# Two transformer blocks on eight cores: modulation sums, convolution taps, low parts of the weights, norms and the form of the own-token products redesigned together

## The chip, the cores and the metric

One Trainium2 chip, 8 cores, one launch. Every core runs the same program on its own copy of the inputs; what differs is a few constants (which 64 tokens are its own, and its retention decays). The metric is the device time in microseconds of the slowest core. Lower is better.

## What is computed

x is 512 tokens by 1024 channels, all in float32. A first block of two layers (a gated convolution, a pooling mixer) is followed by a second block (attention, retention, gating, FFN). Cut to what matters:

```python
# first block, layers 0 and 1
sh, sc, gt = split(silu(c) @ w_mod[i] + b_mod[i], 3)          # 3 x 1024 each
h = rms(x) * norm_g[i] * (1 + sc) + sh
# layer 0
a, b, g = split(h @ cv_w_in, 3)                               # 1024 -> 3 x 1024
y = conv1d_depthwise(a * sigmoid(b), cv_dw, width=31) + cv_db
o = (silu(layernorm(y)) * silu(g)) @ cv_w_out
# layer 1
v, g = split(h @ pl_w_in, 2)
y = per_group(window_mean(v, 2|4|8|16) - v) @ w_grp * scale
o = (y * silu(g)) @ pl_w_out
x = x + gt * o                                                # both layers

# second block
shift1, scale1, gate1, shift2, scale2, gate2 = split(silu(c_2) @ w_ada + b_ada, 6)
hmix = rmsnorm(x) * g_norm1 * (1 + scale1) + shift1
sb_q, sb_k, sb_v, r_q, r_k, r_v, r_g, br = split(hmix @ w_in, ...)   # 1024 -> 11264
o_sb  = stick_breaking_attention(sb_q, sb_k, sb_v)            # 16 heads of 64
o_ret = silu(r_g) * head_rms(retention(rotary(r_q), rotary(r_k), r_v))   # 4 heads
merged = sigmoid(br0) * (o_sb @ w_proj_sb) + sigmoid(br1) * (o_ret @ w_proj_ret)
x = x + gate1 * (merged @ w_out)
a, u = split(hffn @ w_ffn_in, 2)                              # 1024 -> 2 x 2816
x = x + gate2 * ((silu(a) * u) @ w_ffn_out)
return rmsnorm(x) * g_final
```

## The kernel before

Activations are kept transposed: 128 channels on the partitions, 8 blocks of channels, tokens along the free axis. Each core reads all weights itself and exchanges nothing with the others. It computes the first block in full, for all 512 tokens; in the second it computes attention's keys and values and retention's keys for all tokens (kinds sk, sv, rk: 12 "wide" tiles) and everything else for its own 64 tokens only ("own" tiles).

Weights come as a stream of 123 tiles of 1 MB (1024 rows by 256 output columns) on SP's queue into 12 raw slots (`w_raw`). Tiles 0 to 11 are the convolution's input, 12 to 15 its output, 16 to 23 the pooling's input, 24 the groups, 25 to 28 the pooling's output. `N_SB` = 29 is the first tile of the second block: 12 wide and 82 own tiles. The order of work in the second block is a list written out by hand, `PLAN`.

A product in float32 is made of three in the faster format fp32r (`three`, L574 to L576): high part by high, high by low, low by high. So each weight tile is split. The high part `w_hi` is a copy with rounding, by ACT (L1005, L1166) and, in the second block, for two of eight blocks of rows by DVE (L1733). The low part `w_lo` is raw minus high, by DVE (L1388, L1735), and for three or four of the eight blocks by POOL (`low_rest`, L534). Activations get their low part on DVE (`h_lo`, L1397, L1430). Each tile on 512 tokens is 48 matmuls of 512 columns.

The own tiles turn the product round: 128 stationary columns hold the high and the low part of the 64 tokens side by side (`h_both`), and the weights, high and low, stream past them: 16 matmuls of 256 columns per tile (`own_tile`, L772). The four partial products are added and turned back by two small matmuls against a constant `fold` (L754), after ACT copied the sums out of PSUM (`y_copy`, L1200).

The 12 x 1024 values of modulation come from 96 chunks of 512 KB. The first 16 (for the first norm) are loaded into buffers that the convolution uses later, multiplied and added on DVE (L1502, L1506); the other 80 are loaded on POOL's own DMA queue (L527) and multiplied and added by POOL (L557, L559, L562). PE sums each result over the partitions with a column of ones (`mod_sum`, L631).

The convolution has four steps of two channel blocks. Each follows the tiles that make its a, b and g. Of the 31 taps, 6 run on PE as products with diagonal matrices (L684), 25 on DVE: one multiply-add of 128 x 512 per tap and block (L1529 for the first, then L1534). `SPLIT_TAPS` says between which taps DVE makes low parts of the tiles that PE wants next. The two sums are joined in L1565. A norm takes squares on ACT, their mean over channels by PE with a matrix `mean_m`, the root on ACT, and then two passes per block on DVE (L1436, L1430); it begins when the last output tile of the layer before is added to x. POOL's program is one list: the low parts of the first tiles, then per chunk load, multiply, add, and after every second chunk a low part, then low parts to the end.

## Time and profile before

| | |
|---|---|
| median of 2 runs | 1140.29 us (1137.43 to 1143.15) |
| profiled execution, its own time | 1146.98 us |
| its span | 1145.1 us (slowest core, 3; the cores lie between 1121.2 and 1145.1) |
| mean granted TensorE clock of the cores | 0.843 to 0.884 |
| weights and modulation read per core | 182.16 MB, 159 GB/s over the span |

All rows further down are from this one execution. A line names the engine, the source line as L and its number, the operation, and the buffers it writes and reads; numbers are microseconds unless marked ns. PEld is TensorE's loading of stationary weights, which runs beside its matmuls.

### The profile page before, as it was taken

How to read it: one execution, taken by the hardware profiler on the slowest of the kernel's cores; microseconds unless marked ns; L12 is line 12 of the kernel's file. 1: busy time of each engine (PE TensorE's matmuls, PEld its weight loads, DVE VectorE, ACT ScalarE, POOL GpSimd, SP SyncE). 2: the span in 40 equal slices, each digit the busy share in tenths (PEclk: the TensorE clock that was granted, in tenths of full speed). 3: DMA queues.
4: the chain of work that ended last, by engine and by line, in shares of the span. 5: the costliest groups of instructions: out<-in, count | busy, mean ns of one | idle time of the engine just before them, and what ended most of it. 6: DMA issues, size and time to landing. Idle time of an engine off the chain costs nothing.

```text
span 1145.1 us, 12375 instructions; the slowest of 8 cores (1121.2 to 1145.1 us)
## 1 busy us (share of the span) xinstructions
PE 940.4 (82%) x4708; PEld 780.8 (68%) x4708; DVE 873.5 (76%) x893; ACT 392.3 (34%) x519; POOL 748.4 (65%) x481
## 2 busy tenths in 40 slices
PE   3479997685956979789996899999999897677775
PEld 1467656272624757678884899999788897677765
DVE  3769999999987588951748654646668858879997
ACT  2232130310024332222422333534424355446553
POOL 0358776769988998951899259424434657748885
PEclk9687877776857989877887768999899798869999
DMA  9733413233552544443453655434443799658840
GB/s 294 245 89 114 147 50 97 60 87 94 145 149 84 155 163 129 147 128 108 131 178 97 221 160 171 152 144 147 147 154 141 249 321 341 222 190 272 305 159 10
DMA packets 32603, 183.23 MB, mean 160 GB/s; under 512 B 3616, under 2 KB 3872, under 8 KB 17184
## 3 DMA queue, kind: packets, MB, share of 16 engines
q1 hardware_dynamic: 19440, 134.98, 35.4%
q0 software_dynamic: 11520, 41.95, 12.1%
q10 hardware_dynamic: 1584, 5.51, 1.5%
q8 instruction: 38, 0.62, 0.2%
q14 instruction: 21, 0.17, 0.1%
HBM read 182.16 MB, written 0.26 MB: 159 GB/s over the span
## 4 chain that ended last, share of the span: by engine, by line
DVE 48%; PE 40%; issue 6%; ACT 3%; DMA 2%; ACTq 0%; POOLq 0%; DVEq 0%
DVE y_sb L1534 18%; PE ps L574 8%; PE ps L575 8%; PE ps L576 8%; DVE w_lo L1735 5%; PE ps L772 5%; DVE w_lo L1388 3%; DVE w_hi L1733 3%; DMA gs_sb<-mod_stream 2%; DVE h_lo L1430 2%; DVE sa L1436 2%; PE at_ps L631 2%; DVE f_both L1397 2%; PE at_ps L576 1%; PE at_ps L575 1%
## 5 line engine op out<-in xcount | busy, mean ns | idle before, releaser
L534 POOL TENSOR_TENSOR w_lo<-w_raw,w_hi 128x768 fp32r<-128x768 f32 (+2 forms) x96 | 300.7, 3132 | 255.4 <-DVE w_hi L1733 95.7
L574 PE MATMUL ps<-h_hi,w_hi 128*128 128x512 f32 x576 | 254.2, 441 | 82.9 <-DVE h_lo L1430 30.5
L575 PE MATMUL ps<-h_lo,w_hi 128*128 128x512 f32 x576 | 248.1, 431 | 0.0
L576 PE MATMUL ps<-h_hi,w_lo 128*128 128x512 f32 x576 | 246.5, 428 | 0.0
L562 POOL TENSOR_TENSOR mod_acc<-mod_acc,mod_chunk 128x512 f32<-128x512 f32 x140 | 233.3, 1666 | 11.7
L1534 DVE SCALAR_TENSOR_TENSOR y_sb<-ypad,cols,y_sb 128x512 f32<-128x512 f32 x192 | 214.4, 1191 | 0.0
L574 PEld LDWEIGHTS ps<-h_hi,w_hi 128*128 128x128 f32 x576 | 123.5, 214 | 125.0 <-issue 75.0
L559 POOL TENSOR_SCALAR mod_chunk<-mod_chunk,csil 128x512 f32<-128x512 f32 x140 | 148.8, 1063 | 18.9 <-DMA mod_chunk<-mod_stream 16.7
L1166 ACT ACTIVATE w_hi<-w_raw 128x1536 fp32r<-128x1536 f32 (+2 forms) x92 | 138.0, 1500 | 51.8 <-PE ps L576 25.3
L1735 DVE TENSOR_TENSOR w_lo<-w_raw,w_hi 128x1280 fp32r<-128x1280 f32 (+2 forms) x92 | 141.8, 1544 | 16.7 <-ACT w_hi L1166 16.6
L576 PEld LDWEIGHTS ps<-h_hi,w_lo 128*128 128x128 f32 x576 | 123.5, 214 | 27.3
L575 PEld LDWEIGHTS ps<-h_lo,w_hi 128*128 128x128 f32 x576 | 123.8, 215 | 24.4 <-issue 0.3
L772 PE MATMUL ps<-w_hi,h_both 128*128 128x256 f32 x368 | 98.9, 303 | 20.8 <-POOL w_lo L534 17.4
L1388 DVE TENSOR_TENSOR w_lo<-w_raw,w_hi 128x2048 fp32r<-128x2048 f32 (+1 forms) x29 | 67.0, 2312 | 42.9 <-ACT w_hi L1005 42.9
L772 PE MATMUL ps<-w_lo,h_both 128*128 128x256 f32 x368 | 96.5, 297 | 0.0
L772 PEld LDWEIGHTS ps<-w_hi,h_both 128*128 128x128 f32 x368 | 75.7, 206 | 23.3 <-issue 23.2
L1733 DVE CAST w_hi<-w_raw 128x512 fp32r<-128x512 f32 x84 | 79.7, 949 | 2.2 <-PE ps L772 2.1
L772 PEld LDWEIGHTS ps<-w_lo,h_both 128*128 128x128 f32 x368 | 75.8, 206 | 0.1
L1005 ACT ACTIVATE w_hi<-w_raw 128x2048 fp32r<-128x2048 f32 x29 | 55.3, 1907 | 45.2 <-PE ps L576 45.2
L557 POOL TENSOR_SCALAR mod_acc<-mod_chunk,csil 128x512 f32<-128x512 f32 x20 | 18.9, 945 | 74.5 <-PE at_ps L631 70.1
L527 POOL DMA_DIRECT2D mod_chunk<-mod_stream x80 | 48.8, 610 | 26.5 <-POOL mod_acc L562 20.2
L684 PE MATMUL at_ps<-ypad,diag 128*128 128x512 f32 x96 | 54.1, 732 | 6.8 <-DVE ypad L1549 6.8
(246 smaller groups left out, 1608.1 us busy)
## 6 DMA issues: line engine op xcount, KB each, us to landing
w_raw<-w_stream SPq DMA_DIRECT2D x119, 1024.0 KB, 6.6
mod_chunk<-mod_stream POOLq DMA_DIRECT2D x80, 512.0 KB, 4.5
w_raw<-w_stream SPq DMA_DIRECT2D x4, 768.0 KB, 5.6
y_sb<-mod_stream ACTq DMA_DIRECT2D x4, 512.0 KB, 13.6
x_sb<-x_t SPq DMA_DIRECT2D x1, 2048.0 KB, 15.6
gs_sb<-mod_stream ACTq DMA_DIRECT2D x4, 512.0 KB, 21.1
y_sb<-mod_stream SPq DMA_DIRECT2D x4, 512.0 KB, 15.5
gs_sb<-mod_stream SPq DMA_DIRECT2D x4, 512.0 KB, 11.0
```

The costliest lines, as they stand in the source:

```text
L534: nc.gpsimd.tensor_tensor(w_lo_at[part][:, rest], w_raw_at[slot][:, rest], w_hi_at[part][:, rest].bitcast(F32), ALU.subtract).then_inc(w_l ...
L559: nc.gpsimd.tensor_scalar(part, part, scalar, 1.0, ALU.mult, ALU.mult).then_inc(mod_step, 1)
L562: nc.gpsimd.tensor_tensor(acc, acc, part, ALU.add).then_inc(mod_step, 1)
L574: nc.tensor.matmul(out_ap, a_hi, b_hi, start=start, stop=False, skip_group_check=True)
L575: nc.tensor.matmul(out_ap, a_hi, b_lo, start=False, stop=False, skip_group_check=True)
L576: last = nc.tensor.matmul(out_ap, a_lo, b_hi, start=False, stop=stop, skip_group_check=True)
L772: last = nc.tensor.matmul(own_ps[bank], both[:, src0 + k, :], w[:, k, :], start=is_first(item) and k == ks[0] and part == 0, stop=is_last( ...
L1166: nc.scalar.activation(w_hi_at[part_slot(n)][:, 0:kb], w_raw_at[slot][:, 0:kb], ACT.Copy).then_inc(w_hi_done, 1)
L1388: nc.vector.tensor_tensor(w_lo[:, slot, 0:kb], w_raw[:, slot, 0:kb], w_hi[:, slot, 0:kb].bitcast(F32), ALU.subtract).then_inc(w_lo_done, 1)
L1534: nc.vector.scalar_tensor_tensor(y_sb[:, k, :], src[:, t:t + T], cols[:, w + t:w + t + 1], y_sb[:, k, :], ALU.mult, ALU.add).then_inc(conv ...
L1733: nc.vector.tensor_copy(w_hi_at[part][:, rest], w_raw_at[slot][:, rest]).then_inc(w_hi_rest, 1)
L1735: nc.vector.tensor_tensor(w_lo_at[part][:, 0:kb], w_raw_at[slot][:, 0:kb], w_hi_at[part][:, 0:kb].bitcast(F32), ALU.subtract).then_inc(w_l ...
```

## The change

1. *Modulation.* POOL's multiply and add is gone, and DVE's for the first four groups. For the first ten groups each chunk of 512 KB is used on PE as it lands: four matmuls per chunk, each with 32 stationary columns and 256 moving ones, into four different strips of 32 partitions (`mod_step`, L757). `csil` holds silu(c) in one column between zeros, so that a shifted window puts each group's sums on a row of its own; DVE copies them out, and PE adds the four strips and turns them. The other groups are summed by DVE in passes of 128 x 1024 (`late`), placed between the wide tiles, from 56 chunks that POOL's queue loads. x is loaded ahead of the first chunks.
2. *Convolution.* 4 taps on PE instead of 6, the first on ACT, 26 on DVE in one go (L1891) with no splits among them.
3. *Low parts.* For tiles 3 to 11 ACT writes the rounded tile with its sign turned (minus the high part) into `w_lo`, besides the high part itself into `w_hi`. A DMA on POOL's queue then adds the raw tile to `w_lo` (L611), which leaves raw minus high there. PE runs the products with the low part last (`tile_lows_last`, L669, L676). The other tiles before the second block and the wide ones are split by ACT and DVE alone.
4. *Norms by halves.* The last output tile of each layer is computed for 256 tokens and then the other 256 (`last_tile`), with squares, statistics and low parts of the first half beside the second, and the next tile begins on the first half (`tile_by_halves`).
5. *Own tokens without splits.* `own_item` (L1021) multiplies raw float32 weights with float32 activations: 64 stationary columns (the tokens), and the weight tile is now 512 output columns by 4 blocks of rows; its two column halves go one after the other into partitions 0 to 63 and 64 to 127 of one PSUM bank: 8 matmuls of 256 columns per 1 MB. The turn back is two transposes (L988). The own tokens' activations are picked out of x by DVE instead of by matmuls. `ffa` and `ffu` are one item `ff` now.
6. *Buffers.* 17 raw slots instead of 12, opened one after another as the other buffers come free. POOL computes nothing any more.

Rows per engine in the program: PE 4025 before and 2476 after, DVE 584 and 369, ACT 388 and 261, POOL 482 and 12, SP 93 and 129.

```diff
-PE_TAPS = (6, 6, 6, 6)
-SPLIT_TAPS = ((8, 16), (8, 16), (8, 16), (8, 16))
-CONV_STEPS = [2 * (CONV_W - n + 1) for n in PE_TAPS]
+PE_TAPS = (4, 4, 4, 4)
+CONV_STEPS = [2 * (CONV_W - n) for n in PE_TAPS]
...
-RAW_SLOTS = 12
-ONCE = 10
+RAW_SLOTS = 17
+FIRST_SLOTS = (2, 1, 3, 4, 0, 5, 6)
...
+DMA_LOW = tuple(range(N_CONV + 3, N_CONV + 12))
...
-            def low_rest(n):
-                part, slot = part_slot(n), raw_slot(n)
-                rest = slice(dve_blocks(n), tile_blocks(n))
-                high_done(pool, n)
-                nc.gpsimd.tensor_tensor(w_lo_at[part][:, rest], w_raw_at[slot][:, rest], w_hi_at[part][:, rest].bitcast(F32),
-                                        ALU.subtract).then_inc(w_lo_rest, 1)
...
-                for b in range(2):
-                    kb = 2 * q + b
-                    col = kb + (0 if r < 2 else 8)
-                    part, scalar = mod_chunk[:, c % 2, b], csil[:, col:col + 1]
-                    if kb == 0:
-                        nc.gpsimd.tensor_scalar(acc, part, scalar, 1.0, ALU.mult, ALU.mult).then_inc(mod_step, 1)
-                    else:
-                        nc.gpsimd.tensor_scalar(part, part, scalar, 1.0, ALU.mult, ALU.mult).then_inc(mod_step, 1)
-                        pool.wait_ge(mod_step, steps_after(c) - 2 * (1 - b) - 1)
-                        nc.gpsimd.tensor_tensor(acc, acc, part, ALU.add).then_inc(mod_step, 1)
-                if c % 2 == 1 and shared[0] < N_SHARED:
-                    low_rest(shared.pop(0))
...
+            for i, n in enumerate(DMA_LOW):
+                pool.wait_ge(w_negated, i + 1)
+                pool.dma_start(w_lo[:, n % 2].bitcast(F32), w_raw[:, n % 2], accum_op=ALU.add).then_inc(lo_added[n % 2], 16)
+            for c in range(N_EARLY, N_CHUNKS):
+                slot = (c - N_FIRST) % CHUNK_RING
+                if c >= N_EARLY + CHUNK_RING:
+                    pool.wait_ge(late_step, c - CHUNK_RING - N_EARLY + 1)
+                else:
+                    pool.wait_ge(mod_read, N_EARLY)
+                pool.dma_start(mod_chunk[:, slot], mod_stream[c // MOD_CHUNKS, c % MOD_CHUNKS]).then_inc(late_in[slot], 16)
...
+            def tile_lows_last(n, quarter, src_hi=h_hi, src_lo=h_lo):
+                bank, slot = out_bank(n), n % 2
+                high_done(pe, n)
+                steps = [(m, k) for m in range(2) for k in range(KB)]
+                for i, (m, k) in enumerate(steps):
+                    if i in (6, 12):
+                        quarter()
+                    c = slice(P * m, P * m + P)
+                    for part in (src_hi, src_lo):
+                        nc.tensor.matmul(ps[:, bank, m, :], w_hi[:, slot, k, c], part[:, k, :], start=k == 0 and part is src_hi, stop=False,
+                                         skip_group_check=True)
+                split_done(pe, n)
+                for i, (m, k) in enumerate(steps):
+                    if i == 4:
+                        quarter()
+                    c = slice(P * m, P * m + P)
+                    last = nc.tensor.matmul(ps[:, bank, m, :], w_lo[:, slot, k, c], src_hi[:, k, :], start=False, stop=k == KB - 1,
+                                            skip_group_check=True)
+                last.then_inc(tile_done, 1)
+                quarter(True)
...
+                for h in range(2):
+                    for m in range(2):
+                        c = slice(P * m, P * m + P)
+                        for k in range(KB):
+                            three(last_out(n, h)[m], w_hi[:, n % 2, k, c], w_lo[:, n % 2, k, c], src_hi[:, k, HALF[h]], src_lo[:, k, HALF[h]],
+                                  k == 0, k == KB - 1, (tile_done if h and m else half_ready) if k == KB - 1 else None)
+                        if h == 1 and m == 0:
+                            stat_of_half(u, n, 0)
...
-                    last = nc.tensor.matmul(at_ps[:, bank, i:i + 1], mod_acc[:, P * b:P * (b + 1)],
-                                            ones_c[:, 0:1], start=True, stop=True, skip_group_check=True)
...
+                at = PAD_C - (g - first)
+                for b in range(2):
+                    for half in range(2):
+                        t = 32 * (2 * b + half)
+                        last = nc.tensor.matmul(at_ps[t:t + 32, 3, 0:TILE_W], csil[:, 2 * q + b, at:at + 32],
+                                                chunk[:, b, TILE_W * half:TILE_W * half + TILE_W], start=begin, stop=end,
+                                                skip_group_check=True)
+                last.then_inc(mod_read, 1)
...
-                    for part, w in enumerate(parts_of(n)):
-                        last = nc.tensor.matmul(own_ps[bank], both[:, src0 + k, :], w[:, k, :],
-                                                start=is_first(item) and k == ks[0] and part == 0,
-                                                stop=is_last(item) and k == ks[-1] and part == 1, skip_group_check=True)
-                last.then_inc(tile_done, 1)
...
+                for part in range(2):
+                    n = TILE_NO[item] + part
+                    pe.wait_ge(w_landed[raw_slot(n)], 16 * RAW_USE[n])
+                    blocks_here = own_blocks(item, part)
+                    for kk in range(blocks_here):
+                        k = OWN_KB * part + kk
+                        if ready is not None:
+                            came, count, step = ready
+                            if k % step == 0:
+                                pe.wait_ge(came, count + (src0 + k) // step + 1)
+                        first = is_first(item) and k == 0
+                        final = is_last(item) and part == 1 and kk == blocks_here - 1
+                        for ab in range(2):
+                            r = slice(OWN * ab, OWN * ab + OWN)
+                            last = nc.tensor.matmul(own_ps[bank][r, :], src[:, src0 + k, :],
+                                                    raw_own[raw_slot(n)][:, kk, TILE_W * ab:TILE_W * ab + TILE_W],
+                                                    start=first, stop=final, skip_group_check=True)
+                    last.then_inc(tile_done, 1)
+            def first_value_highs():
...
+                if n in DMA_LOW:
+                    nc.scalar.activation(w_lo[:, slot], w_raw[:, slot], ACT.Copy, scale=-1.0).then_inc(w_negated, 1)
...
+                        nc.vector.scalar_tensor_tensor(mod_acc[:, :], chunk, vec, mod_acc[:, :], ALU.mult,
+                                                       ALU.add).then_inc(late_step, 1)
...
-                        if t == 0:
-                            nc.vector.tensor_scalar(y_sb[:, k, :], src[:, 0:T], cols[:, w:w + 1], cols[:, db:db + 1],
-                                                    ALU.mult, ALU.add).then_inc(conv_step, 1)
+                        if t == 1:
+                            dve.wait_ge(first_tap, 2 * j + m + 1)
```

What the rewriting moves, at three places. First DVE, in the first of the convolution's four steps, from the padded product `ypad` to the joined sum; L1549, L1529, L1534 and L1565 before have L1907, L1891 and L1915 as their counterparts. Before:

```order
L1549 TENSOR_TENSOR ypad<-sa 128x512 [waits sig_ready,a_copied,tile_done]
L1549 TENSOR_TENSOR ypad<-sa 128x512
L1388 TENSOR_TENSOR w_lo<-w_raw,w_hi 128x1024 [waits w_hi_done]
L1529 TENSOR_SCALAR y_sb<-ypad,cols 128x512 [waits y_ready]
L1529 TENSOR_SCALAR y_sb<-ypad,cols 128x512
L1534 SCALAR_TENSOR_TENSOR y_sb<-ypad,cols,y_sb 128x512 [waits conv_step] x14
L1388 TENSOR_TENSOR w_lo<-w_raw,w_hi 128x1024 [waits w_hi_done,tile_done]
L1534 SCALAR_TENSOR_TENSOR y_sb<-ypad,cols,y_sb 128x512 [waits conv_step] x16
L1388 TENSOR_TENSOR w_lo<-w_raw,w_hi 128x1024 [waits w_hi_done,tile_done]
L1534 SCALAR_TENSOR_TENSOR y_sb<-ypad,cols,y_sb 128x512 [waits conv_step] x18
L1565 TENSOR_TENSOR y_sb<-at_ps,y_sb 128x512 [waits conv_step,pe_taps_done] x2
```

And the same piece of DVE's program in the changed kernel:

```order
L1907 TENSOR_TENSOR ypad<-sa 128x512 [waits sig_ready,a_copied,tile_done]
L1907 TENSOR_TENSOR ypad<-sa 128x512
L1891 SCALAR_TENSOR_TENSOR y_sb<-ypad,cols,y_sb 128x512 [waits first_tap,y_ready]
L1891 SCALAR_TENSOR_TENSOR y_sb<-ypad,cols,y_sb 128x512 [waits first_tap]
L1891 SCALAR_TENSOR_TENSOR y_sb<-ypad,cols,y_sb 128x512 [waits conv_step] x50
L1915 TENSOR_TENSOR y_sb<-at_ps,y_sb 128x512 [waits conv_step,pe_taps_done] x2
```

The three low parts are gone from between the taps, and 52 multiply-adds stand in a row; the first tap's product, which ACT makes now, is waited for as `first_tap`.

Second PE, in the convolution, where one tile ends, a step's taps on PE follow and the next tile begins. Before:

```order
L575 MATMUL ps<-h_lo,w_hi 128x512
L576 MATMUL ps<-h_hi,w_lo 128x512
L684 MATMUL at_ps<-ypad,diag 128x512 [waits conv_step,diag_ready,y_ready]
L684 MATMUL at_ps<-ypad,diag 128x512 x11
L631 MATMUL at_ps<-ones_c,mod_acc 128x1 [waits mod_step,mods_ready]
L631 MATMUL at_ps<-ones_c,mod_acc 128x1 x7
L574 MATMUL ps<-h_hi,w_hi 128x512 [waits w_lo_rest_done,w_lo_done,w_hi_done]
```

In the changed kernel:

```order
L676 MATMUL ps<-h_hi,w_lo 128x512 [waits w_lo_added_1,w_hi_done]
L676 MATMUL ps<-h_hi,w_lo 128x512 x3
L757 MATMUL at_ps<-early_chunk_69,csil 32x256 [waits mod_chunk_loaded_4]
L757 MATMUL at_ps<-early_chunk_69,csil 32x256 x3
L676 MATMUL ps<-h_hi,w_lo 128x512 x12
L757 MATMUL at_ps<-mod_chunk,csil 32x256 [waits mod_chunk_loaded_0]
L757 MATMUL at_ps<-mod_chunk,csil 32x256 x3
L899 MATMUL at_ps<-ypad,diag 128x512 [waits conv_step,diag_ready,y_ready]
L899 MATMUL at_ps<-ypad,diag 128x512 x7
L669 MATMUL ps<-h_hi,w_hi 128x512 [waits w_hi_done]
```

The products with the low part, which stood third of every three, stand at the tile's end behind a wait for the accumulating DMA (`w_lo_added_1`); chunks of the modulation stand among them, taps are 8 instead of 12, and the next tile waits for its high part alone.

Third PE, in the FFN's first layer, between two units of 256 output columns. Before:

```order
L754 MATMUL at_ps<-own_const,y_copy 128x64 [waits y_taken,y_copied]
L754 MATMUL at_ps<-own_const,y_copy 128x64
L772 MATMUL ps<-w_hi,h_both 128x256 [waits w_lo_rest_done,w_lo_done,y_copied,w_hi_rest_done,w_hi_done]
L772 MATMUL ps<-w_lo,h_both 128x256
L772 MATMUL ps<-w_hi,h_both 128x256
```

In the changed kernel, where a unit is two tiles and 512 output columns:

```order
L988 MATMUL at_ps<-eye_r,y_copy 128x128 [waits mods_ready,y_taken,y_copied]
L988 MATMUL at_ps<-eye_r,y_copy 128x128
L1021 MATMUL ps<-w_raw_136,h_own 64x256 [waits w_landed_12,y_copied]
L1021 MATMUL ps<-w_raw_136,h_own 64x256 x7
L1021 MATMUL ps<-w_raw_137,h_own 64x256 [waits w_landed_13]
L1021 MATMUL ps<-w_raw_137,h_own 64x256 x7
```

PE waits for the landed tile itself where it waited for four parts of a split, and a tile is 8 rows of 64 stationary columns for 16 of 128.

## Rows read from the trace of the kernel before

**Rows 1.** The page, part 1: busy time, share of the span, instructions by engine.

```profile
PE 940.4 (82%) x4708; PEld 780.8 (68%) x4708; DVE 873.5 (76%) x893; ACT 392.3 (34%) x519; POOL 748.4 (65%) x481
```

**Rows 2.** The page, part 2: GB/s in 40 slices of 28.6 us.

```profile
GB/s 294 245 89 114 147 50 97 60 87 94 145 149 84 155 163 129 147 128 108 131 178 97 221 160 171 152 144 147 147 154 141 249 321 341 222 190 272 305 159 10
```

**Rows 3.** The page, part 4: the chain that ended last, by engine and line.

```profile
DVE 48%; PE 40%; issue 6%; ACT 3%; DMA 2%; ACTq 0%; POOLq 0%; DVEq 0%
DVE y_sb L1534 18%; PE ps L574 8%; PE ps L575 8%; PE ps L576 8%; DVE w_lo L1735 5%; PE ps L772 5%; DVE w_lo L1388 3%; DVE w_hi L1733 3%; DMA gs_sb<-mod_stream 2%; DVE h_lo L1430 2%; DVE sa L1436 2%; PE at_ps L631 2%; DVE f_both L1397 2%; PE at_ps L576 1%; PE at_ps L575 1%
```

**Rows 4.** Stages: us, busy us (instructions) by engine; granted clock, DMA share, GB/s.

```profile
0.00:83.00 83.00, 44.32 (x146) 31.54 (x147) 48.54 (x60) 22.86 (x28) 22.90 (x20) 0.82 0.66 205
83.00:330.00 247.00, 198.40 (x605) 136.43 (x604) 246.15 (x227) 45.38 (x71) 193.50 (x139) 0.75 0.35 102
330.00:438.00 108.00, 84.88 (x314) 59.18 (x313) 80.36 (x73) 37.97 (x50) 95.33 (x81) 0.85 0.44 137
438.00:534.00 96.00, 86.08 (x338) 70.17 (x337) 60.12 (x61) 25.89 (x23) 60.02 (x47) 0.86 0.44 137
534.00:615.00 81.00, 73.68 (x281) 60.41 (x280) 47.44 (x47) 26.21 (x35) 67.86 (x60) 0.77 0.44 143
615.00:937.00 322.00, 305.05 (x1959) 281.98 (x1959) 206.69 (x239) 125.95 (x159) 159.34 (x86) 0.88 0.52 175
937.00:1104.00 167.00, 122.68 (x884) 117.75 (x882) 149.24 (x154) 92.53 (x134) 122.15 (x42) 0.90 0.78 268
1104.00:1145.00 41.00, 25.28 (x192) 23.39 (x192) 34.95 (x36) 15.52 (x21) 27.26 (x10) 0.98 0.03 12
```

**Rows 5.** Timelines of ACT and PE in the FFN: start, length, instruction [idle before].

```profile
1040.61 0.38 ACT L1200 ACTIVATE y_copy<-ps 128x256 f32<-128x256 f32 x1 [1.32 <-PE ps L772]
...
1047.57 0.38 ACT L1200 ACTIVATE y_copy<-ps 128x256 f32<-128x256 f32 x1 [1.44 <-PE ps L772]
...
1046.90 0.28 PE L772 MATMUL ps<-w_hi,h_both 128*128 128x256 f32 x1
1047.02 0.28 PE L772 MATMUL ps<-w_lo,h_both 128*128 128x256 f32 x1
```

**Rows 6.** Timelines of DVE and POOL at two places of the convolution.

```profile
243.19 12.01 DVE L1534 SCALAR_TENSOR_TENSOR y_sb<-ypad,cols,y_sb 128x512 f32<-128x512 f32 x18
...
245.83 11.60 POOL L534 TENSOR_TENSOR w_lo<-w_raw,w_hi 128x1024 fp32r<-128x1024 f32 x1 [9.55 <-ACT w_hi L1005]
...
317.03 11.70 DVE L1534 SCALAR_TENSOR_TENSOR y_sb<-ypad,cols,y_sb 128x512 f32<-128x512 f32 x9
...
318.24 1.12 POOL L559 TENSOR_SCALAR mod_chunk<-mod_chunk,csil 128x512 f32<-128x512 f32 x1
```

**Rows 7.** Groups by line: count | busy us, mean ns | idle before.

```profile
L1534 DVE SCALAR_TENSOR_TENSOR y_sb<-ypad,cols,y_sb 128x512 f32<-128x512 f32 x192 | 214.4, 1191 | 0.0
...
L772 PEld LDWEIGHTS ps<-w_hi,h_both 128*128 128x128 f32 x368 | 75.7, 206 | 23.3 <-issue 23.2
```

**Rows 8.** The first 45 us, columns as in rows 4; landing times of L527's loads.

```profile
0.00:45.00 45.00, 14.24 (x33) 8.04 (x34) 19.22 (x30) 12.91 (x18) 4.79 (x6) 0.84 0.96 304
...
DMA to landing us min/median/max: 3.7/4.5/8.6
```

**Rows 9.** Timeline of PE in the convolution.

```profile
110.75 0.43 PE L574 MATMUL ps<-h_hi,w_hi 128*128 128x512 f32 x1
111.01 0.43 PE L575 MATMUL ps<-h_lo,w_hi 128*128 128x512 f32 x1
...
111.54 12.77 PE L684 MATMUL at_ps<-ypad,diag 128*128 128x512 f32 x24
```

**Rows 10.** The chain through the convolution's norm, and PE's first matmul of block two.

```profile
361.26 1.69 DVE h_lo L1397
...
364.65 1.67 DVE h_lo L1397
...
614.65 0.77 PE L574 MATMUL ps<-h_hi,w_hi 128*128 128x512 f32 x1 [7.32 <-DVE h_lo L1430]
```

1672 lines of the change are left out of this document (923 added, 749 removed).

## Prediction

> **What bounds the kernel now.** I read the page from its top. Part 1 says that no engine is full: PE 82%, DVE 76%, POOL 65% [rows 1]. The slices show the queues at 50 to 180 GB/s for most of the time, where they reach 341 when pressed [rows 2]. The chain that ended last is 48% DVE and 40% PE, and its largest line is the convolution's multiply-add, L1534, with 18% of the span [rows 3]. So the answer hangs on stages, and I cut the span into eight of them [rows 4], at these points: 83 us, the first gated product; 330, the last convolution sum; 438, the first pooling tile; 534, the last of the pooling tiles; 615, the first matmul of the second block; 937, the retention's values; 1104, the last of the FFN's first layer. In 83 to 330 DVE is busy for 246 of 247 us: DVE bounds. From 376 on PE is nearly full, with holes at each norm. In 615 to 937 PE is busy for 305 of 322 us: PE bounds. In 937 to 1104 PE is busy for 123 of 167 us and DVE for 149: there each 1 MB of weights costs 3.4 us (ACT's copies of two units lie 6.96 us, two tiles, apart), which DVE and POOL take to split it [rows 5].
>
> One thing is behind much of it. The reader is to look at the same DVE instruction twice [rows 6]. From 243.2 to 255.2 us 18 steps of L1534 take 12.01 us, 0.667 us each, and the one POOL instruction beside them, which begins at 245.8, lasts 11.6 us though its like take 3: it stands still. From 317.0 on, with POOL's short modulation steps getting through, nine steps take 11.70 us, 1.30 us each. Over the line the mean is 1.19 us [rows 7]. DVE and POOL hold each other up. The Trainium skill, page "SBUF — State Buffer", section "Who interferes with whom", says that the two share a port pair under an exclusive lock.
>
> **Part by part.** Sums are made against this execution: 1145.1 us of span, 1147.0 in all, 0.6% above the median of 1140.3.
>
> *Head, 0 to 83 us.* Both mods and x are needed before any tile. Before, DVE sums them in two halves of 4 MB, and the second half waits for slot reuse; the products come at 83 us. Now x comes first, and each of 16 chunks goes to PE as it lands. In front of the last chunk lie 12.5 MB; at 304 GB/s [rows 8] that is 41 us, with latency 45. Then turn, gain, scale, split of two blocks (6 us), and the last 24 matmuls of the two first tiles (9 us): 60, and the product at 61. PE has 22 us of tiles there in 25 us, so it may be late: 58 to 70.
>
> *Convolution, 83 to 330.* It loses all of POOL's work (mods 140 + 140 + 20 steps, low parts), and DVE loses the splits of nine tiles. DVE now does 26 steps x 2 per block: 52 x 0.667 = 34.7, four other passes 2.6, semaphores 1.5, so 38.8, times four 155 us. PE: matmuls of 512 columns start 0.26 us apart in this stage [rows 9], those of 256 columns 0.12 us apart where the granted clock is near full [rows 5], so a tile of 48 costs 12.6 or 11.5 us; a full-fp32 one costs 1.06 us (12 of two records each in 12.77 [rows 9]). Nine tiles 113, 32 taps 34, eight sums 8.5, 24 mod chunks. Per chunk four matmuls of 32 columns by 256: no row shows a matmul on part of the array. Bounds: side by side they cost one, half of 1.06 = 0.53 us; one after another 2.1. I take the first, since the four write different partitions and use different columns of the array: 13 us. Laid out in order, PE ends tile 3 at +27, taps of block 1 at +74, tile 7 at +103, tile 9 at +149, six sums and tile 10 at +168, two sums at +170. So PE is last, not DVE at +156: 170 us for 247.
>
> The low parts of nine tiles come by a negated copy (ACT, 1.9 us as its other copies), then an accumulating DMA. The nearest row is the 512 KB load from POOL's queue, 4.5 us to landing, beside the same DVE steps [rows 8]. Twice the bytes, in SBUF: I bound it by 5 us and by twice the worst load, 18. PE asks for it two thirds into the tile, some 21 us after the slot came free, and ACT's chain takes 4. I take 8, hidden. Behind the waiting DMA on POOL's queue stand only the 56 late chunks, which DVE wants a hundred microseconds later. The page named above (section "A bandwidth-pool intuition that's wrong") warns that a DMA issued from GpSimd waits for descriptors while DVE holds the shared ports; by that it would land late here, and it is a rival below.
>
> *Norms and first out projection, 330 to 438.* Per block DVE now needs three passes of 0.65 us against some 1.1 before, 3.39 us from one block's low part to the next [rows 10]: centring 5, statistics 5, root and tables 4, eight blocks 18, sums 2 = 34 against 46. Three tiles 35. Norm by halves: statistics of the first half run during the last tile, so the hole before the second block's first matmul (7.3 us [rows 10]) is 4, and the next tile is paced by DVE at 15. Total 88 for 108.
>
> *Pooling tiles, 438 to 534.* DVE, without POOL, needs about 11 us per pair against 12.6 of PE: PE bounds, 7 x 12.6 = 88 for 96. *Group and second out projection, to 615:* 28 + 38 + 4 = 70 for 81.
>
> *Wide part, 615 to 937.* Twelve wide tiles unchanged, 138 us at 11.5. The 28 own tiles (1 MB each) change form: from 16 matmuls of 256 columns at 0.12 us = 1.9 us [rows 5] to eight full-fp32 ones with 64 stationary columns. Alone each costs half of the tap's 1.06, 0.53 us, or 0.43 to 0.48 where the clock is near full. Bounds as for the mods: pairs side by side 1.7 us per tile, one after another 4.3. I take side by side with some load of weights showing, 2.2. The Trainium skill, "TensorEngine Tiling (Array Packing)", section "Theoretical Speedup", gives up to 2x for a side of 64 or less, and its "Key Properties" a drain at each change of mode; no row here shows either. Sum: 138 + 28 x 2.2 = 62, attention 27, retention scores, turns and mixing 23, unit turns and mods 12 = 262. The same count of before gives 268, and 322 were measured, so the count misses a sixth; hidden stalls shrink with DVE's load, I take 38: 300. DVE's new work there (24 late steps of 1.2 us, from the 1024-column pass) is 29 of 300 us and lies beside PE.
>
> *Second part, 937 to 1145.* No splits, so no 3.4 us per tile. 54 tiles x 2.2 = 119, and holes at the heads' norms, the two drains, the second norm and the end (a norm's chain of some nine small steps at 1 us, twice, and two drains of 4: 26): 145. The transfers: 54 MB at the 341 GB/s that a slice reaches [rows 2] are 3.1 us each. Seventeen slots allow some 14 MB ahead, since the last 30 us before this part take no weights; 40 x 3.1 = 124 plus the end's 15. So queue and PE end together: 145 for 208, bounds 135 and 185.
>
> *Sum:* 61 + 170 + 88 + 88 + 70 + 300 + 145 = 922 of span, 924 in all, less 0.6%: 918 us. Before: 1140.
>
> **Rivals.**
> 1. *Narrow matmuls don't run side by side.* For: no row shows that they do. Against: nothing but the different partitions. Own tiles +1.9 us x 82 = 156; 40 chunks x 1.6 = 64. 918 + 220 = 1138, no change.
> 2. *The other side: side by side is denied and the weight loads show too.* Each full-fp32 matmul has two loads of about 0.2 us [rows 7]; 656 matmuls x 0.4 = 262 more: 1400, slower. Against: before, such loads hide behind matmuls. It decides from the point where an own tile costs over 2.2 + (1163 - 918) / 82 = 5.2 us, with rival 1's chunks less.
> 3. *The accumulating DMAs land late* (the page's rule above: DVE's back-to-back steps starve POOL). At 18 us each PE waits 5 us in each of nine tiles and refills slip: +50, 968. For: the lock that rows 6 show. Against: POOL's loads landed in 4.5 us, worst 8.6, in the same stage [rows 8].
> 4. *DVE's slowness isn't POOL's doing.* 208 x (1.19 - 0.667) = 109, less the 15 that PE hides, +95: 1013. Against: rows 6.
> 5. *The change doesn't do what it says in the end part:* slots open late, 7 MB ahead: 47 x 3.5 = 163 + 15, +33: 951.
>
> **How the numbers follow.** Forecast 0.80, rival 1 0.06, rival 2 0.02, rival 3 0.06, rival 4 0.03, rival 5 0.03. A measurement of this kernel can tell about 2% from no change. Faster by over 2%: all but rivals 1 and 2, 0.92. Same: 0.06. Slower: 0.02. For the range: the stage sums can each be off by 5 to 10% in either direction, most of all the wide part (262 to 322) and the convolution (155 if DVE ends last, 190 if PE's granted clock stays at the 0.75 that rows 4 show there): 855 to 985 holds the forecast and rivals 3 and 5; rivals 1, 2 and 4 stay outside with 0.11.
>
> **What would show it.** Right: L1891, the step's new line, at 0.65 to 0.70 us; first product near 61 us, last convolution sum near 231, first wide matmul near 480, retention values near 777; own tiles at 2.2 us where the queue is ahead; POOL's page line without compute. Step by step it is wrong if PE rows in the convolution wait for `lo_added`, if 64-column matmuls start over 0.4 us apart and not in pairs, if the wide part keeps its 322 us, or if PE waits for w_raw in the last 145 us. The forecast as a whole falls if the own tile costs 4 us or more.

## The result, and the profile after

The changed kernel takes 820.06 us (median of 9 runs, 818.97 to 821.28) where the kernel before, on the same chips, takes 1139.47 us: 0.720 of the time, 95% interval 0.7187 to 0.7213. Some executions, of whatever kernel, have cores with a lower clock and end later; such a run is called slow here and left out of the medians of the changed kernel (one of 831.85 us) and of the experiments. Forecast were 918 us with a range of 855 to 985. The direction was right and the size was not: the time lies 35 us below the range.

The page of the profiled execution (819.03 us, span 817.2), parts 1, 2 and 4, answers to [rows 1 to 3]:

```profile
PE 784.0 (96%) x4796; PEld 591.0 (72%) x4796; DVE 475.8 (58%) x691; ACT 267.5 (33%) x373; POOL 38.4 (5%) x72
...
PEclk9999999999999999999999999999999999999997
...
PE 66%; DVE 21%; DMA 6%; ACT 3%; issue 2%; SPq 1%; DVEq 0%; ACTq 0%
```

PE went from 82% to 96%, POOL from 65% to 5%, DVE from 874 us to 476. The second line, the tenths of the granted clock in 40 slices, is the one I had not counted on: TensorE's granted clock is full (1.00 in the rows below, 2.4 GHz) nearly throughout. Over the eight cores it is 0.988 to 0.998 here, and 0.976 to 0.998 in the nine timed runs; of before it was 0.843 to 0.884.

The same stages, cut at the same events, as in [rows 4] (us, busy us and instructions of PE, its weight loads, DVE, ACT, POOL; granted clock, DMA share, GB/s):

```profile
0.00:64.00 64.00, 52.12 (x296) 31.34 (x297) 24.17 (x44) 23.83 (x32) 0.90 (x7) 0.97 0.92 282
64.00:213.00 149.00, 147.97 (x693) 96.29 (x692) 147.13 (x223) 59.39 (x73) 9.50 (x12) 1.00 0.75 208
213.00:295.30 82.30, 80.83 (x424) 64.83 (x423) 64.91 (x95) 45.82 (x66) 4.23 (x8) 1.00 0.36 123
295.30:373.00 77.70, 77.70 (x352) 63.69 (x351) 60.58 (x80) 26.05 (x25) 8.44 (x16) 1.00 0.60 203
373.00:431.00 58.00, 58.00 (x308) 49.47 (x308) 42.46 (x49) 23.36 (x30) 4.23 (x8) 1.00 0.57 191
431.00:683.00 252.00, 250.17 (x1770) 210.73 (x1769) 119.09 (x158) 65.02 (x91) 11.08 (x21) 1.00 0.80 262
683.00:776.00 93.00, 90.27 (x765) 58.75 (x763) 13.74 (x36) 19.82 (x49) 0.00 (x0) 1.00 1.00 341
776.00:817.00 41.00, 26.93 (x200) 15.87 (x198) 3.73 (x9) 4.25 (x10) 0.00 (x0) 0.89 0.65 215
```

| stage | before | forecast | measured | off by |
|---|---|---|---|---|
| head, to the first gated product | 83 | 61 | 64 | +3 |
| convolution | 247 | 170 | 149 | -21 |
| norm, first out projection, first pooling tile | 108 (without that tile) | 88 | 82 | -6 |
| seven pooling tiles | 96 (eight) | 88 | 78 | -10 |
| group and second out projection | 81 | 70 | 58 | -12 |
| wide part | 322 | 300 | 252 | -48 |
| second part | 208 | 145 | 134 | -11 |
| sum | 1145 | 922 | 817 | -105 |

Where to look in it: from 64 us to 776 us PE is busy for 705 of 712 us. In the convolution both PE and DVE are full, and only in 683 to 776 do the queues reach their 341 GB/s with a DMA share of 1.00.

Timelines of the convolution: DVE's row of 52 steps, and two neighbouring matmuls of PE (start, length); they answer to [rows 6] and [rows 9]:

```profile
64.78 34.55 DVE L1891 SCALAR_TENSOR_TENSOR y_sb<-ypad,cols,y_sb 128x512 f32<-128x512 f32 x52 [0.41 <-ACT y_sb L1423]
...
205.05 0.39 PE L669 MATMUL ps<-h_hi,w_hi 128*128 128x512 f32 x1
205.28 0.39 PE L669 MATMUL ps<-h_lo,w_hi 128*128 128x512 f32 x1
```

A step takes 34.55 / 52 = 0.664 us, as forecast. But matmuls of 512 columns start 0.23 us apart, not the 0.26 of [rows 9]; a tile of 48 costs 10.9 us and not 12.6.

The accumulating DMAs (L611), the waits for weights of the own tiles' line L1021, matmuls and weight loads together (us, times), the last long piece of the chain, and PE's wait for DVE at the end of the convolution:

```profile
DMA to landing us min/median/max: 6.9/10.2/13.6
...
  DMA w_raw<-w_stream: 20.8, 14
...
770.92 32.44 DMA w_raw<-w_stream
...
212.59 1.98 PE L911 MATMUL at_ps<-y_sb,mean_m 128*128 128x512 f32 x4 [1.03 <-DVE y_sb L1915]
```

### The profile page after: what moved, and what is told of

Same layout as the page of the kernel before. It is cut to its first block, busy times and chain, and to the rows that moved or that the text cites. A ratio compares the mean times of both kernels' runs of the same rounds, so it can differ in the third digit from the quotient of the medians.

```text
span 817.2 us, 11403 instructions; the slowest of 8 cores (811.7 to 817.2 us)
## 1 busy us (share of the span) xinstructions
PE 784.0 (96%) x4796; PEld 591.0 (72%) x4796; DVE 475.8 (58%) x691; ACT 267.5 (33%) x373; POOL 38.4 (5%) x72
## 4 chain that ended last, share of the span: by engine, by line
PE 66%; DVE 21%; DMA 6%; ACT 3%; issue 2%; SPq 1%; DVEq 0%; ACTq 0%
DVE y_sb L1891 17%; PE ps L1021 15%; PE ps L626 9%; PE ps L628 9%; PE ps L627 9%; PE ps L669 7%; DMA w_raw<-w_stream 4%; PE ps L676 4%; DMA gs_sb<-mod_stream 2%; PE at_ps L1181 2%; PE at_ps L1113 1%; PE at_ps L988 1%; PE at_ps L1127 1%; PE at_ps L1101 1%; PE at_ps L1141 1%
## 5 line engine op out<-in xcount | busy, mean ns | idle before, releaser
L1891 DVE SCALAR_TENSOR_TENSOR y_sb<-ypad,cols,y_sb 128x512 f32<-128x512 f32 x208 | 138.2, 746 | 1.5 <-ACT y_sb L1423 1.5
L626 PE MATMUL ps<-h_hi,w_hi 128*128 128x512 f32 (+1 forms) x304 | 114.7, 377 | 2.4 <-DVE h_lo L1817 1.6
L628 PE MATMUL ps<-h_hi,w_lo 128*128 128x512 f32 (+1 forms) x304 | 110.1, 362 | 0.0
L627 PE MATMUL ps<-h_lo,w_hi 128*128 128x512 f32 (+1 forms) x304 | 109.9, 362 | 0.0
L669 PE MATMUL ps<-h_hi,w_hi 128*128 128x512 f32 x240 | 97.2, 405 | 0.0
L669 PE MATMUL ps<-h_lo,w_hi 128*128 128x512 f32 x240 | 93.7, 390 | 0.0
L1021 PE MATMUL ps<-w_raw,h_own 128*64 128x256 f32 x736 | 84.1, 382 | 1.1 <-DVE h_own L2071 0.8
L1021 PEld LDWEIGHTS ps<-w_raw,h_own 128*64 128x64 f32 x736 | 51.9, 137 | 27.9 <-issue 3.1
L1761 DVE SCALAR_TENSOR_TENSOR mod_acc<-mod_chunk,c_silu,mod_acc 128x1024 f32<-128x1024 f32 x42 | 53.8, 1282 | 22.8 <-DMA mod_chunk<-mod_stream 21.1
L676 PE MATMUL ps<-h_hi,w_lo 128*128 128x512 f32 x240 | 58.3, 392 | 0.0
L669 PEld LDWEIGHTS ps<-h_hi,w_hi 128*128 128x128 f32 x240 | 45.0, 188 | 15.8 <-issue 6.7
L1685 DVE TENSOR_TENSOR w_lo<-w_raw,w_hi 128x2048 fp32r<-128x2048 f32 x19 | 43.5, 2289 | 17.8 <-ACT w_hi L1280 17.8
L676 PEld LDWEIGHTS ps<-h_hi,w_lo 128*128 128x128 f32 x240 | 44.7, 188 | 11.2 <-issue 2.1
L669 PEld LDWEIGHTS ps<-h_lo,w_hi 128*128 128x128 f32 x240 | 45.1, 188 | 10.1 <-issue 1.2
L620 POOL DMA_DIRECT2D mod_chunk<-mod_stream x56 | 29.9, 547 | 336.1 <-DVE mod_acc L1758 190.6
L2081 DVE TENSOR_TENSOR w_lo<-w_raw,w_hi 128x2048 fp32r<-128x2048 f32 x10 | 22.9, 2288 | 22.0 <-ACT w_hi L1531 22.0
## 6 DMA issues: line engine op xcount, KB each, us to landing
w_lo<-w_raw POOLq DMA_DIRECT2D x9, 1024.0 KB, 10.2
```

Of the source, the lines that this page charges most:

```text
L620: pool.dma_start(mod_chunk[:, slot], mod_stream[c // MOD_CHUNKS, c % MOD_CHUNKS]).then_inc(late_in[slot], 16)
L626: nc.tensor.matmul(out_ap, a_hi, b_hi, start=start, stop=False, skip_group_check=True)
L627: nc.tensor.matmul(out_ap, a_hi, b_lo, start=False, stop=False, skip_group_check=True)
L628: last = nc.tensor.matmul(out_ap, a_lo, b_hi, start=False, stop=stop, skip_group_check=True)
L669: nc.tensor.matmul(ps[:, bank, m, :], w_hi[:, slot, k, c], part[:, k, :], start=k == 0 and part is src_hi, stop=False, skip_group_check=True)
L676: last = nc.tensor.matmul(ps[:, bank, m, :], w_lo[:, slot, k, c], src_hi[:, k, :], start=False, stop=k == KB - 1, skip_group_check=True)
```

## The experiments

Two questions were open after the result: which of the reasons for the gain hold, and why the sum was 105 us too long. The first four runs look at POOL, at TensorE's clock and at the own tiles' form.

### POOL steps put back into the convolution (pool_conv)

```diff
             for i, n in enumerate(DMA_LOW):
                 pool.wait_ge(w_negated, i + 1)
                 pool.dma_start(w_lo[:, n % 2].bitcast(F32), w_raw[:, n % 2], accum_op=ALU.add).then_inc(lo_added[n % 2], 16)
+                for _ in range(6):
+                    pool.wait_ge(spare_step, spare[0])
+                    nc.gpsimd.tensor_scalar(spare_t, spare_t, 1.0, 1.0, ALU.mult, ALU.mult).then_inc(spare_step, 1)
+                    spare[0] += 1
```

> The changed kernel with 54 extra POOL steps of 128x512 on a spare tile, six after each of the nine accumulating DMAs of the convolution; nothing else moved, results untouched. Theory A (DVE and POOL hold each other up, as the rows of before show): where a POOL step runs, the convolution's step takes 1.2 to 1.3 us for 0.66, the mean of L1891 rises from 0.746 to 0.85 to 1.0 us, and the convolution (64 to 213 us, 149 us) takes 180 to 200 us; the whole 850 to 870 us. Rival B (DVE was slow in before for another reason, its splits or its waits): the steps keep 0.66 us and the whole stays within 5 us of 820. For the clock: if POOL's work itself lowers TensorE's granted clock, the convolution shows 0.8 or less from its start; if only TensorE's stops do, the clock stays at 1.00 until TensorE first waits for DVE.

Measured: 845.42 us, +25, below theory A's 850 to 870; the convolution ends at 229 us, 165 after its start, where 180 to 200 were expected. The mean length of one instruction of the line rises from 0.746 to 0.807 us (in a row they start 0.664 us apart, as neighbours overlap a little), less than theory A's 0.85, and the reason is in the timelines of POOL and DVE:

```profile
114.27 6.21 POOL L620 TENSOR_SCALAR mg<-mg 128x512 f32<-128x512 f32 x6
127.72 0.89 POOL L616 DMA_DIRECT2D w_lo<-w_raw  x1 [7.24 <-ACT w_lo L1289]
128.33 19.02 POOL L620 TENSOR_SCALAR mg<-mg 128x512 f32<-128x512 f32 x1
...
109.23 26.37 DVE L1901 SCALAR_TENSOR_TENSOR y_sb<-ypad,cols,y_sb 128x512 f32<-128x512 f32 x35
```

The reader is to see both faces of it. Six POOL steps get through in 6.21 us; the next one, of the same kind and size, takes 19.02 us while DVE's row goes on beside it. While POOL gets in, DVE pays: 35 steps take 26.37 us, 0.753 each for 0.664. So the two do exclude each other, and who gets through changes from moment to moment; A's mechanism holds, and its size depends on how often POOL wins. Over the four steps of the convolution DVE's rows take 39.86, 37.64, 40.36 and 34.55 us for 34.55 each, 14 us more. Another part of the 25 us comes by POOL's queue: the last accumulating DMA was issued only at 232 us, behind POOL steps that stood still, and PE waited for it (us, times, longest):

```profile
PE ps L636 <- DMA w_lo<-w_raw: 8.0, 1, 8.0
```

Before had the same two faces [rows 6]. The Trainium skill, "SBUF — State Buffer", section "Who interferes with whom", describes an exclusive lock between the two, and this trace agrees that they exclude each other.

### Modulation made small in the kernel before (before_small_mods)

```diff
-                        nc.gpsimd.tensor_scalar(part, part, scalar, 1.0, ALU.mult, ALU.mult).then_inc(mod_step, 1)
-                        nc.gpsimd.tensor_tensor(acc, acc, part, ALU.add).then_inc(mod_step, 1)
+                        nc.gpsimd.tensor_scalar(part[:, 0:8], part[:, 0:8], scalar, 1.0, ALU.mult, ALU.mult).then_inc(mod_step, 1)
+                        nc.gpsimd.tensor_tensor(acc[:, 0:8], acc[:, 0:8], part[:, 0:8], ALU.add).then_inc(mod_step, 1)
```

> The kernel before, with POOL's modulation steps (the multiply and the add of 7 of 8 blocks of rows, 280 instructions) on 8 of 512 columns; so most of the modulation's sums are left out, and everything else stands. POOL's busy time falls from 748 to about 390 us. Theory A: the convolution's step L1534 falls from 1.19 to 0.70 to 0.80 us, which is 80 to 100 us of DVE time in 83 to 330 us, and the whole falls to 1040 to 1070 us. Rival B: L1534 keeps 1.1 us or more and the whole stays above 1120 us. For the clock, theory C: TensorE stops as often for norms and splits, so the granted clock stays between 0.8 and 0.9; rival D: it rises to 0.95 or more.

Measured: 1008.39 us, 0.883 of before (interval 0.862 to 0.904): 32 us below theory A's range. The line of the step, which answers to [rows 7]:

```profile
L1534 DVE SCALAR_TENSOR_TENSOR y_sb<-ypad,cols,y_sb 128x512 f32<-128x512 f32 x192 | 146.2, 835 | 0.0
```

192 steps now occupy 146.2 us for 214.4, 68 us less, and the last of them begins at 256 us for 327. The two profiled executions are 139 us apart, and their stages, cut at the same matmuls of PE, divide this: the convolution has 69 us of it, the norm with the first out projection 18, the pooling tiles 20, the group and second out projection 14, the wide part 16 and the rest 2. Rival B is out, and with it rival 4 of the prediction. Of the 319 us that the whole change gives, some 130 are to be had by shrinking POOL's modulation alone. POOL's busy time fell to 538 us and not to 390, and the clock rose to 0.91 to 0.93: above C's 0.8 to 0.9 and short of D's 0.95, so the run does not decide between them.

### Pauses of TensorE (pauses)

```diff
+                pool.wait_ge(tile_done, n)
+                pool.wait_ge(paused, i)
+                for s in range(8):
+                    pool.wait_ge(spare_step, spare[0])
+                    nc.gpsimd.memset(spare_t, 1.0).then_inc(spare_step, 1)
...
             def tile_lows_last(n, quarter, src_hi=h_hi, src_lo=h_lo):
+                if n in DMA_LOW:
+                    pe.wait_ge(paused, DMA_LOW.index(n) + 1)
```

> The changed kernel with a pause of TensorE of some 4 to 5 us ahead of each of tiles 3 to 11 (it waits for nine light memsets that POOL begins once the tile before is done). POOL computes next to nothing. The nine pauses alone are 9 x 4.5 = 40 us in the convolution, of which some 10 can be hidden where TensorE had slack; the whole would be 850 to 860 us at full clock. Theory C (before's low clock came from TensorE's stops and restarts): after the pauses the granted clock reads 0.5 to 0.85 as in before, matmuls of 512 columns start 0.26 us apart or more for 0.227, and the whole is 870 to 900 us. Rival D (it came from POOL's and DVE's load): the clock stays at 1.00 outside of the first microseconds after a pause and the whole is at most 860 us.

Measured: 838 us (two runs, 836.06 and 839.96; a third was slow, 915.93). Only three of the nine pauses made PE wait, 12.9 us in all, 4.3 the longest. The clock of the convolution was 0.95 for 1.00. The expectation of 40 us of stops was wrong, so the run does not decide; longer ones follow (stops, below).

### The own tiles' column halves one after the other (own_serial, own_serial8)

```diff
-                    for kk in range(blocks_here):
+                    for ab, kk in [(ab, kk) for ab in range(2) for kk in range(blocks_here)]:
...
-                        for ab in range(2):
+                        if True:
```

> The changed kernel with the two loops over a tile's column halves swapped: first all four blocks of rows into partitions 0 to 63, then all four into 64 to 127, so that no two neighbouring matmuls use different columns of the array; the arithmetic is the same. Theory E (neighbours on different columns run side by side, so that a tile of eight costs 1.83 us): a tile costs 3.4 to 3.7 us, the 28 tiles of the wide part add 45 to 52 us, the 54 of the end add less where the weights' transfers are last (5 to 15 us more than the 54 x 3.5 = 189 us against 134), and the whole is 915 to 935 us. Rival F (a matmul with 64 stationary columns is as short by itself, order is without effect): within 5 us of 820.

Measured: 842.19 us, +22. Neither theory: a tile costs 64.79 / 28 = 2.31 us in the wide part for 51.22 / 28 = 1.83. The union of L1021's matmuls in 431 to 683 us, first in the changed kernel, then in this run:

```profile
431.00:683.00 252.00, 51.22 (x448) 31.01 (x448) 1.00 0.80 262
...
431.00:683.00 252.00, 64.79 (x448) 44.05 (x448) 1.00 0.77 246
```

To price it by itself, the run micro puts groups of 32 such matmuls behind the kernel's end:

```diff
+            pe.wait_ge(out_stored, 16)
...
+            for i in range(32):
+                nc.tensor.matmul(at_ps[64 * (i % 2):64 * (i % 2) + 64, i // 2 % 2, 0:256], f_flat[:, 64 * (i // 2 % 16):64 * (i // 2 % 16) + 64], w_flat[:, 0:256], start=True, stop=True, skip_group_check=True)
+            for i in range(32):
+                nc.tensor.matmul(at_ps[0:64, i % 2, 0:256], f_flat[:, 64 * (i % 16):64 * (i % 16) + 64], w_flat[:, 0:256], start=True, stop=True, skip_group_check=True)
...
```

> The changed kernel with a row of full-fp32 matmuls behind its end, in groups of 32 on the same data: 64 stationary columns by 256 in alternate halves of the partitions, then always in the lower half, then by 512 in the lower half, by 512 alternating, then 128 stationary columns by 256, then 32 by 256 in four strips in turn, 32 by 256 in one strip, 32 by 512 in one strip. Theory E (neighbours run side by side): alternating 0.22 us per matmul, the same half 0.43; four strips 0.11, one strip 0.43. Theory G (narrow stationary operands are shorter by themselves, and only their loads show): 0.22 us alternating and 0.29 in one half for 256 columns, 0.43 to 0.45 in both for 512 columns, and 0.44 for 128 by 256; of the strips, one alone costs at most 0.22 by 256.

The timeline (two records per matmul, 32 matmuls per group): 64 columns alternating, 64 in one half, 128 columns, 32 in four strips, 32 in one strip (the groups of 512 moving columns are left out):

```profile
860.69 7.13 PE L1285 MATMUL at_ps<-w_raw,f_own 128*64 128x256 f32 x64
867.65 13.98 PE L1287 MATMUL at_ps<-w_raw,f_own 128*64 128x256 f32 x64
...
922.76 14.08 PE L1293 MATMUL at_ps<-w_raw,f_own 128*128 128x256 f32 x64
936.77 3.66 PE L1295 MATMUL at_ps<-w_raw,f_own 128*32 128x256 f32 x64
940.25 13.98 PE L1297 MATMUL at_ps<-w_raw,f_own 128*32 128x256 f32 x64
```

Per matmul that is 0.223, 0.437, 0.440, 0.114 and 0.437 us. Theory E holds and G falls: a narrow matmul is no shorter by itself, and two halves or four strips run side by side. The Trainium skill, "TensorEngine Tiling (Array Packing)", section "Theoretical Speedup", gives up to 2x for 64 and 4x for 32; here it is 1.96x and 3.8x. What own_serial shows beside it is that matmuls overlap at each change of half even with four of one half in a row: a tile has two changes and costs 3.50 - 2.31 = 1.19 us less than without overlap, 0.6 per change, more than the 0.43 that one pair side by side saves. The follow-up moves the halves further apart:

> The changed kernel with the column halves further apart: for both tiles of an item first all eight matmuls into partitions 0 to 63, then all eight into 64 to 127. In the row of matmuls by itself one half alone took 0.437 us per matmul and alternating halves 0.223; with four in a row (the run own_serial) a tile of eight cost 2.31 us, where 8 x 0.437 = 3.50 would be no overlap and 1.78 full overlap. So each of the two changes of half in a tile saved about 0.6 us: TensorE starts on the next half while the last one or two matmuls of the first are still under way, and no further ahead. Then half as many changes give 3.5 - 0.6 = 2.9 us per tile: the wide part +17 us on own_serial, the end 54 x 2.9 = 157 us for 146, and the whole 865 to 885 us. Rival: TensorE runs ahead as far as it likes, the order is nearly free, and the whole stays at 840 to 848 us.

Measured: 909.04 us (and a slow run of 934.27). In 431 to 683 us:

```profile
431.00:683.00 252.00, 81.06 (x416) 50.70 (x416) 1.00 0.65 224
```

81.06 / 26 = 3.12 us per tile, for 2.9 expected: a change of half saves 0.38 us here and saved 0.6 in own_serial, and why they differ no run shows. My sum of the whole (865 to 885) was too low: at 3.12 us the 28 tiles of the wide part cost 36 us more, the 54 of the end take 168 us, and the end's norms and drains, some 20 us (an estimate from the 26 forecast for them), come on top of them instead of beside the transfers, 188 us for 134. That makes 817 + 36 + 54 = 907, the profiled span. So the order of the halves alone is worth some 90 us, and the rival of free order is out.

### A second trace of the kernel before (before_again)

> The kernel before once more, unchanged, for a second trace. If the granted clock of 0.81 that held for tens of microseconds in the first trace belongs to this kernel, the same stretches (83 to 330, 530 to 610 us) show it again on most cores; if it comes and goes, other stretches show it, the time is within 1% of 1140, and only the low readings behind TensorE's stops (0.5 to 0.7) stand at the same places.

Measured: 1134.68 us. PE's matmuls in the convolution, at a granted clock of 1.00, and the convolution's stage:

```profile
101.11 0.39 PE L574 MATMUL ps<-h_hi,w_hi 128*128 128x512 f32 x1
101.34 0.40 PE L575 MATMUL ps<-h_lo,w_hi 128*128 128x512 f32 x1
...
83.00:330.00 247.00, 177.52 (x601) 122.88 (x600) 246.56 (x216) 41.92 (x68) 188.09 (x147) 0.85 0.33 104
```

They start 0.23 us apart, where the first trace had 0.26 at 0.81 [rows 9]. The long stretches of 0.81, which lies between the levels of 1.2 and 2.4 GHz, are gone from core 3 (core 5 has one from 80 to 168 us), and the whole is only 1% shorter, since DVE sets that stage: it ends 10 us later than in the first trace, though PE runs faster in it. So the pace on which I priced PE was that of one execution, and of some of its cores. In the first trace cores 0, 1, 4 and 5 read 0.92 to 0.93 in 534 to 615 us, where core 3 read 0.77 [rows 4]; core 0:

```profile
534.00:615.00 81.00, 69.17 (x280) 53.97 (x279) 59.99 (x59) 27.75 (x39) 74.64 (x64) 0.92 0.47 149
```

What stays in both traces is a clock below full in the convolution: in this stage 0.85 where PE is busy for 178 of 247 us.

### Longer stops, and POOL beside a full TensorE (stops, pool_wide)

Stops uses the same pauses, of 16 memsets, ahead of tiles 17, 19, 21 and 23 (`STOPS` names the late load behind which POOL runs each):

```diff
+                if c - N_EARLY in STOPS:
+                    n = STOPS[c - N_EARLY]
+                    pool.wait_ge(tile_done, n)
+                    for s in range(16):
+                        pool.wait_ge(spare_step, spare[0])
+                        nc.gpsimd.memset(spare_t, 1.0).then_inc(spare_step, 1)
```

> The changed kernel with four stops of TensorE of 8 to 10 us, ahead of the pooling tiles 17, 19, 21 and 23 (it waits for 16 light memsets of POOL); nothing else moved. Stops alone: 4 x 9 = 36 us, 856 us in all. Theory C (a stop lowers the granted clock, and what follows pays): behind each stop some microseconds read 0.5, matmuls of 512 columns start 0.43 us apart there for 0.227, each stop costs 2 to 4 us more than it lasts, and the whole is 864 to 872 us; the stretches between stops are back at 1.00. Rival H (after stops on all cores together a level of 0.81 stays for tens of microseconds, as in the first trace of before): the pooling tiles cost 12.6 us for 10.9, and the whole is 875 us or more.

Measured: 893.77 us. All four stops bit. PE's waits for them on core 2 (us, times, longest), and its timeline behind the second:

```profile
PE ps L685 <- POOL mg L632: 37.9, 4, 9.8
...
338.04 0.79 PE L685 MATMUL ps<-h_hi,w_hi 128*128 128x512 f32 x1 [9.37 <-POOL mg L632]
338.63 0.63 PE L685 MATMUL ps<-h_lo,w_hi 128*128 128x512 f32 x1
339.06 0.63 PE L685 MATMUL ps<-h_hi,w_hi 128*128 128x512 f32 x1
...
341.61 0.40 PE L685 MATMUL ps<-h_hi,w_hi 128*128 128x512 f32 x1
341.85 0.39 PE L685 MATMUL ps<-h_lo,w_hi 128*128 128x512 f32 x1
```

For 3.6 us the matmuls start 0.43 us apart (the lower level, 1.2 GHz), then 0.23: the restart costs 8 matmuls times 0.2 us, 1.6 us per stop. This is theory C's mechanism, below its price of 2 to 4 us: 817 + 38 + 4 x 1.6 = 861 us, and cores 2, 3, 6 and 7 took 860.0 to 866.2. But rival H came too, on cores 0, 1, 4 and 5, and made the whole slower than C's 864 to 872. On core 0 the level of 0.81 began between the second and the third stop and lasted until some 580 us. Core 0 between these stops, then core 0 and core 2 of the same execution from 440 to 560 us, behind all four:

```profile
350.00:360.00 10.00, 10.00 (x39) 8.34 (x39) 4.53 (x4) 2.83 (x2) 0.00 (x0) 0.81 0.03 11
...
440.00:560.00 120.00, 119.44 (x682) 102.23 (x682) 78.47 (x111) 38.65 (x55) 7.17 (x14) 0.81 0.58 199
...
440.00:560.00 120.00, 118.33 (x837) 102.41 (x837) 75.37 (x104) 42.11 (x61) 8.44 (x16) 1.00 0.77 265
```

Core 0 did 682 matmuls at 0.81 where core 2 did 837 at 1.00; their spans are 888.7 and 860.0 us. So of the 72 us between core 0 and the changed kernel, some 29 are this level.

For pool_wide the two POOL steps of pool_conv's kind follow each late load (`for _ in range(2)` behind L620).

> The changed kernel with 112 extra POOL steps of 128x512, two behind each of its 56 late loads (213 to 600 us), where TensorE sets the pace and DVE has slack. If POOL's work lowers the granted clock (rival D), the clock there reads 0.8 to 0.95 and the whole is 850 us or more. If not (theory C), it stays at 1.00 and the whole is 820 to 830 us; some late loads start later, up to 1.3 us each.

Measured: 839.63 and 834.59 us, above theory C's 820 to 830 and below rival D's 850. All cores have the same POOL steps, and the slower ones are those with the level of 0.81. Core 2 and core 0 in 360 to 510 us:

```profile
360.00:510.00 150.00, 149.67 (x802) 126.65 (x802) 99.70 (x125) 47.38 (x64) 43.10 (x52) 0.81 0.63 203
...
360.00:510.00 150.00, 148.26 (x954) 126.58 (x954) 106.56 (x130) 50.59 (x69) 54.11 (x63) 1.00 0.75 237
```

Core 0 has POOL busy for 54 of 150 us, its clock is 1.00, and its span is 817.0 us, that of the changed kernel. So in this run POOL's work as such doesn't lower the clock, and where DVE isn't the bound it costs nothing. What brings the level of 0.81 stayed open: it came with stops (stops) and without them (pool_wide, taps6), on some cores and not on others of the same execution. In these traces it came to neighbours in pairs: cores 0 and 1 with 4 and 5 in 440 to 560 us of stops, cores 2 and 3 in 360 to 510 us of pool_wide, while the other two cores of their die read 1.00. The Trainium skill, "TensorE: Matmul & The Clock Gate", Part 1, tells of a limiter at 13/16 of the clock once three cores of a die run dense matmuls. 13/16 is 0.81, so the level may be this one; but the condition alone does not bring it here: all eight cores of the changed kernel have PE busy for 704 or 705 of the 712 us from 64 to 776 and read 1.00.

### Three parts undone one at a time (slots11, dve_lows, taps6)

```diff
-RAW_SLOTS = 17
+RAW_SLOTS = 11
...
-SLOT_OPENS = {after_tile(("rk", 2)) + 8: (8, 10), after_tile(("rk", 3)) + 10: (7, 9), after_tile(("psb", 1)) + 12: (15, 11, 12, 13, 14),
-              after_tile(("psb", 1)) + 17: (16,)}
+SLOT_OPENS = {after_tile(("rk", 2)) + 8: (8, 10), after_tile(("rk", 3)) + 10: (7, 9)}
```

> The changed kernel with 11 raw slots instead of 17: the six that open last never open. The prediction's sum has the last part's 54 MB at 3.1 us each less what is ahead: six fewer ahead cost 6 x 3.1 = 18 us, 838 us in all. Rival: TensorE sets the end (54 x 1.8 = 97 us of tiles) and the slots only hold early copies; then 820 to 824 us.

Measured: 839.16 us (three runs; a fourth was slow, 899.58), +19, for 18 expected. The waits for weights of the own tiles' matmuls alone over the whole kernel, first in the changed kernel, then here (us, times, longest):

```profile
PE ps L1021 <- DMA w_raw<-w_stream: 8.8, 7, 2.2
...
PE ps L1020 <- DMA w_raw<-w_stream: 23.1, 21, 2.1
```

So the end is bound by how much of the weights has come ahead, and the prediction's price of 3.1 us per megabyte is near: 19 / 6 = 3.2.

For dve_lows `DMA_LOW` is empty, and DVE splits tiles 3 to 11 between its taps:

```diff
-                convolve(j, 1, CONV_W - PE_TAPS[j])
+                t0 = 1
+                for tile, t1 in zip(((3, 4), (5, 6, 7), (8, 9), (10, 11))[j], (8, 16, 24)):
+                    convolve(j, t0, t1)
+                    split(tile, tile % 2)
+                    t0 = t1
+                convolve(j, t0, CONV_W - PE_TAPS[j])
```

> The changed kernel without its accumulating DMAs: the low parts of tiles 3 to 11 are made by DVE, one each after every eighth tap, and ACT's negated copies are gone; products with low parts still last. If DVE sets the convolution's pace, nine times 2.29 us come on top: +18 to +22 us, 838 to 842 us. If TensorE sets it (the prediction's step: 'PE is last, not DVE'), most of it hides: 820 to 828 us.

Measured: 842.51 us, +22.4. DVE's 9 x 2.29 = 20.6 us come out in full, so DVE has no slack in the convolution; in the changed kernel itself it is last by the 1.03 us that PE waits for its last sum (above). Here, one split among DVE's steps, and PE's longest wait for DVE:

```profile
74.98 2.29 DVE L1686 TENSOR_TENSOR w_lo<-w_raw,w_hi 128x2048 fp32r<-128x2048 f32 x1
...
PE at_ps L900 <- DVE ypad L1908: 14.8, 1, 14.8
```

> The changed kernel with 6 taps of the convolution on TensorE for 4, and 24 steps per block on DVE for 26. DVE has 4 x 2 x 2 = 16 steps of 0.66 us less, 10.6 us; TensorE has 16 matmuls of 0.92 us more, 14.7 us. If DVE alone sets the convolution's end (149 us measured for DVE's 4 x 37.3), the whole falls by up to 10 us, to 810. If both are full, as 147 of 149 us busy on DVE and 148 on TensorE say, TensorE becomes last: +4 to +14 us, 824 to 834 us.

Here only `PE_TAPS = (6, 6, 6, 6)` differs. Measured: 843.95 us. Cores 6 and 7 had the level of 0.81 from 690 us on and a span of 842, and cores 0 and 1 for a shorter time; so cores 2 to 5 are compared, with mean clocks of 0.988 to 0.996. They end at 823.8 to 828.3 us, for 811.7 to 817.2 in the changed kernel: 10 to 13 us later. On core 3 DVE waits at the convolution's end:

```profile
226.28 4.27 DVE L1919 TENSOR_TENSOR y_sb<-y_sb,at_ps 128x512 f32<-128x512 f32 x7 [14.38 <-PE at_ps L911]
```

With four taps DVE is last, by 1 us, with six PE is. The division of 4 and 26 stands at the balance; none of the runs points to a version that beats the changed kernel.

## Why the prediction missed

**Right.** *POOL and DVE hold each other up, and the step goes to 0.664 us.* pool_conv and before_small_mods show both directions. *The own tiles run side by side*, 2.2 us forecast and 1.83 measured; so rivals 1 and 2 don't hold. *The mods cost 0.53 us per chunk:* four strips in micro, 4 x 0.114 = 0.46. *The accumulating DMAs are hidden:* 8 us forecast, 10.2 measured, and PE never waits for one, so rival 3 is out; only in pool_conv, with POOL at work, did PE wait once, for 8.0 us. The delay that the Trainium skill tells of ("SBUF — State Buffer", section "A bandwidth-pool intuition that's wrong (but worth ruling out)"), and that stood behind this rival, was measured beside a `tensor_copy` of DVE. Beside the two-input multiply-adds of this kernel the nine DMAs landed in 6.9 to 13.6 us; no run here times one without DVE beside it. *Slots:* 14 tiles of 1 MB ahead were forecast, and some 15 were (an estimate: the last weights land at 803 us, and 120 us at 341 GB/s are 39 of the part's 54 tiles); slots11 shows the price of one. *The head* came at 64 us for 61.

**Wrong, first: the pace of PE.** The prediction says "matmuls of 512 columns start 0.26 us apart in this stage", and priced the tiles of the convolution, the pooling and the second out projection at 12.6 us. That row stood at a granted clock of 0.81, a level that core 3 of before_again does not have at this place. The changed kernel ran at 1.00, and pays 0.227 us and 10.9 per tile. By the prediction's own counts PE needs 149 us for 170 in the convolution (nine tiles 98, 32 taps 29, eight sums 7, mods 13, and the 1.5 that laying them out added), 76 for 88 in the pooling tiles, and 5 less in the second out projection. The stages' rows had it: the clock stood at 0.77 to 0.86 in stages that PE was said to bound [rows 4]. I took it as a property of the kernel and put even the range's upper end on it ("190 if PE's granted clock stays at the 0.75"), but no lower end on its rise. It also turned a step round: "PE is last, not DVE". With PE at 149, the forecast's own 155 for DVE would have been last; DVE is last, by 1 us, and its term was 1.5 us too long per step of the convolution, 4 x 37.3 = 149 for 4 x 38.8. So of the 21 us there 15 are the pace and 6 are DVE's term.

**Wrong, second: the 38 us of "hidden stalls" in the wide part.** The allowance came from the same count of before, 268 for 322 measured, and I called the difference hidden stalls. PE's windows don't show stalls: it is busy for 305 of 322 us. The count was too low, and most of what it missed the change removes. The own tiles of before cost more than the 1.9 us I had, as the busy time of L772 in the wide part shows: 459 matmuls at 16 per tile are 28.7 tiles, 2.29 us each, 11 us more than counted. Turning the own tiles' sums back was counted with the modulation's sums at 12 us: before has 108 matmuls for it (L754, the second line), the changed kernel 26 records (L988, the last line). The columns are span, PE, in the first line also the weight loads, clock, DMA share and GB/s:

```profile
615.00:937.00 322.00, 65.59 (x459) 62.61 (x460) 0.88 0.52 175
...
615.00:937.00 322.00, 16.37 (x108) 0.88 0.52 175
...
431.00:683.00 252.00, 5.09 (x26) 1.00 0.80 262
```

And the products of attention and retention became one full-fp32 product for three of fp32r: the queries' product with the keys is 96 matmuls before and 32, in 64 records, after. The two traces divide the stage when the times from each start of a matmul to the next are added up by kind (core 3 before, core 2 after; waits are in them):

| PE in the wide part, us | before | after | forecast |
|---|---|---|---|
| twelve wide tiles | 151 | 138 | 138 |
| own tiles | 66 | 50 | 62 |
| products of attention and retention | 48 | 34 | |
| turning sums back | 18 | 2 | |
| modulation's sums | 11 | 6 | |
| picking out the own tokens | 8 | 0 | |
| the rest | 20 | 21 | |
| the last five together | 105 | 63 | 62 |

The count of 262 was right in its parts but for the own tiles, 12 us too many, and nothing of the 38 was needed. No run undoes these parts one at a time, so how much of before's figures is its lower clock, 0.88, stays open.

**Wrong, third: what ends the second part.** It took 134 us for 145. The forecast let queue and PE end together. With own tiles at 1.83 us PE's sum is 99 + 26 = 125; the queue's was 124 + 15 = 139, and it is the queue that ends: the last weights land 120 us into the part, and the end takes 14. That PE waits for `w_raw` there was named as a sign of a wrong step, and it came: 8.8 us in seven waits.

The four stages between the head and the second block lie 49 us below the forecast (21 + 6 + 10 + 12), the head 3 above. Of the 49 the pace explains some 34 (15, 12 and 5, and 2 in the first out projection), DVE's term 6; the other 9 I did not trace. 49 - 3 + 48 for the wide part + 11 for the second are the 105. The range missed because most of its terms leaned the same way and it was spread around their sum.

## What to carry to other kernels

When a forecast takes a duration from a row, read the granted clock that belongs to it. Here a stop of 9.4 us was followed by 3.6 us at half clock, and the level of 0.81 came and went between executions and between cores. So look at the other cores of the trace too, price the instructions that stay at both paces, and give the range an end for each. Where a count of instructions falls short of a stage, find which instructions the missing microseconds belong to, and whether the change removes them, before an allowance carries them over. Work for an idle engine is no gain if it holds up the one that bounds, as POOL's modulation held up DVE for some 130 us; a slower-looking way (a DMA that adds, 10 us) can be free.

## What was not expected of the hardware

A POOL step of 128x512 that takes 1.03 us took 19.02 us beside a row of DVE steps. Full-fp32 matmuls in different column strips overlapped even when four of one half stood in a row (2.31 us per tile for 3.50 in one half alone and 1.78 alternating). And cores of one program, in one execution, ran side by side at 0.81 and at 1.00 for 120 us and more, with the same instructions.
